# Hybrid streaming encoder on one core: the turned local kernel is loaded by SyncE, small state copies become maxima, the block diagonal is copied behind the local kernel

## The diff under test

Three edits, all in the SSM steps. The eight loads of the turned local kernel are issued by SP, in step m behind the loads of `inputs_by_time(m+1)`, and for step 7 behind the loads of `cv` and `ck`, that is ahead of the load of tile 37; SP waits there for the store of the local kernel to land. ACT no longer issues them, copies the local kernel and the block diagonal right behind `trig`, and only then does `y_copy` and the store. DVE makes the three small copies as maxima of a value with itself, the two of `fin` in the other order.

```diff
--- before.py
+++ after.py
@@ -613,6 +613,15 @@
                         sp.dma_start(u2[m % 2][r:r + 16], u_away[m, 64 * b:64 * b + 64, q * NB:(q + 1) * NB]
                                      .rearrange("(w k) c -> k w c", k=16)).then_inc(u_loaded[m % 2], 16)
 
+            def turned_by_time(m):
+
+                sp.wait_ge(t_stored, 16 * (m + 1))
+                for b in range(2):
+                    for q in range(SB):
+                        r = 64 * b + 16 * q
+                        sp.dma_start(t2[r:r + 16, :, 16 * q:CH], t_away[m, 64 * b:64 * b + 64, 0:CH - 16 * q]
+                                     .rearrange("(w k) c -> k w c", k=16)).then_inc(turned_loaded, 16)
+
             def outputs_by_channel(m):
 
                 sp.wait_ge(y_stored, 16 * (m + 1))
@@ -631,10 +640,12 @@
                     sp.wait_ge(u_stored, 16 * 8)
                     inputs_by_time(0)
                     inputs_by_time(1)
-                if t >= 19 and (t - 16) % 3 == 0:
+                if t >= 16 and (t - 16) % 3 == 0:
                     m = (t - 16) // 3
-                    sp.wait_ge(y_ps, m)
-                    inputs_by_time(m + 1)
+                    if m:
+                        sp.wait_ge(y_ps, m)
+                        inputs_by_time(m + 1)
+                    turned_by_time(m)
                 if t >= 20 and (t - 17) % 3 == 0:
                     outputs_by_channel((t - 17) // 3 - 1)
             for t0, name in ((T_PATT, "p_att"), (T_GLU, "w_glu"), (T_PSSM, "p_ssm"), (T_WOUT, "w_out"), (T_XK, "w_xk"),
@@ -656,6 +667,7 @@
                         sp.wait_ge(tab_ps, 16)
                         sp.dma_start(cv[:], a["cache_win_v"][0, 0].rearrange("w h d -> w (h d)")).then_inc(cache_loaded, 16)
                         sp.dma_start(ck[:], a["cache_win_k"][0, 0].rearrange("w h d -> w (h d)")).then_inc(cache_loaded, 16)
+                        turned_by_time(7)
                     if t0 == T_PATT and j == 3:
                         flat = "w h d -> w (h d)"
                         sp.wait_ge(va_cp, 3)
@@ -1095,17 +1107,6 @@
 
             whole_turns(1)
 
-            def turned_loads(m):
-
-                if m:
-                    act.wait_ge(y_ps, m)
-                act.wait_ge(t_stored, 16 * (m + 1))
-                for b in range(2):
-                    for q in range(SB):
-                        r = 64 * b + 16 * q
-                        act.dma_start(t2[r:r + 16, :, 16 * q:CH], t_away[m, 64 * b:64 * b + 64, 0:CH - 16 * q]
-                                      .rearrange("(w k) c -> k w c", k=16)).then_inc(turned_loaded, 16)
-
             def xm_copy(m):
 
                 act.wait_ge(x_tab, 2 * m + 2)
@@ -1161,21 +1162,18 @@
             def ssm_step(m):
 
                 trig(m + 1)
+                toep_copy(m)
+                xm_copy(m + 1)
                 if m:
                     y_copy(m - 1)
-                toep_copy(m)
                 store_toep(m)
                 for i, t in enumerate(SSM_SLABS[m]):
-                    if i == 1:
-                        turned_loads(m)
                     split_h(t + AHEAD, t + AHEAD)
                     if i == 1:
                         xt_copy(m + 1)
                         if m < 6:
                             whole_turns(m + 2)
                     z_out(t)
-                    if i == 0:
-                        xm_copy(m + 1)
                     if i == 1 and m < 6:
                         products(m + 2)
 
@@ -1201,7 +1199,6 @@
             store_toep(7)
             split_h(a35 + AHEAD, a35 + AHEAD)
             z_out(a35)
-            turned_loads(7)
             split_h(b35 + AHEAD, b35 + AHEAD)
             act.wait_ge(va_ps, 1)
             act.wait_ge(kx_ready, 2)
@@ -1828,9 +1825,11 @@
                 v.scalar_tensor_tensor(rot[:, 1], rot[:, 1], 2.0, ei[b][:], ALU.mult, ALU.mult)
                 seq(v.tensor_tensor(rot[:, 3], rot[:, 3], er[b][:], ALU.mult))
                 seq(v.tensor_tensor(hs[:, 1, :, 1:NB + 1], rot[:, 1], rot[:, 3], ALU.add))
-                v.tensor_copy(fin[:, :, PB * m:PB * m + PB, 0:1], hs[:, :, :, NBP:NBP + 1])
-                seq(v.tensor_copy(fin[:, :, PB * m:PB * m + PB, 1:2], hs[:, :, :, NB:NB + 1]))
-                v.tensor_copy(hs[:, :, :, NBP:NBP + 1], init[:, :, PB * m:PB * m + PB].unsqueeze(3)).then_inc(h_ready, 1)
+                ends = [hs[:, :, :, n:n + 1] for n in (NBP, NB)]
+                start = init[:, :, PB * m:PB * m + PB].unsqueeze(3)
+                v.tensor_tensor(fin[:, :, PB * m:PB * m + PB, 1:2], ends[1], ends[1], ALU.max)
+                seq(v.tensor_tensor(fin[:, :, PB * m:PB * m + PB, 0:1], ends[0], ends[0], ALU.max))
+                v.tensor_tensor(ends[0], start, start, ALU.max).then_inc(h_ready, 1)
 
             def last_gate():
```

## The program it belongs to

```python
def ssm_block(u, h_re, h_im, disc, c_re, c_im):
    ...
    bu_re = jnp.einsum('blgk,gpk->blgp', ug, bbar_re)
    bu_im = jnp.einsum('blgk,gpk->blgp', ug, bbar_im)
    ...
    _, _, s_re, s_im = lax.associative_scan(scan_combine, (a_re, a_im, bu_re, bu_im), axis=1)
    y = (jnp.einsum('blgp,gkp->blgk', s_re, c_re.astype(jnp.float32))
         - jnp.einsum('blgp,gkp->blgk', s_im, c_im.astype(jnp.float32)))
    return y.reshape(bsz, length, SSM_WIDTH), s_re[:, -1], s_im[:, -1]
```

## The kernel as it stood

| what | value |
| --- | --- |
| median of 3 runs | 1146.94 us (1146.49 to 1147.14) |
| the profiled execution, its own time | 1146.74 us |
| span of its trace | 1144.9 us |
| PE busy | 1126.8 us (98%) |
| PE weight loads busy | 1042.0 us (91%) |
| DVE busy | 726.6 us (63%) |
| ACT busy | 568.6 us (50%) |
| POOL busy | 246.4 us (22%) |
| mean granted TensorE clock | 0.995 of full speed |

### Its profile

How to read it: one execution, slowest core, us unless ns; L and a number is a source line. 1 busy time by engine, 2 the same in 40 slices (tenths; PEclk the granted TensorE clock), 3 DMA queues, 4 the chain that set the end, 5 groups by cost and what they waited for, 6 DMA issues and landing times.

```text
span 1144.9 us, 20106 instructions
## 1 busy us (share of the span) xinstructions
PE 1126.8 (98%) x8128; PEld 1042.0 (91%) x8128; DVE 726.6 (63%) x1186; ACT 568.6 (50%) x1073; POOL 246.4 (22%) x211
## 2 busy tenths in 40 slices
PE   9999999999999999999999999999999999999997
PEld 8999999999779999998889988889889889989986
DVE  6555898997784645554773453574859438626845
ACT  6563765653787533343664242454327415614642
POOL 1065887871110000000000000000044015013203
PEclk9999999999999999999999999999999999999999
DMA  8442435446102543354556103215332323242152
GB/s 216 134 144 78 107 101 164 140 137 178 49 2 89 183 131 91 117 170 115 171 160 213 64 20 116 68 45 177 94 88 77 111 74 82 86 129 62 55 178 83
DMA packets 154140, 128.75 MB, mean 112 GB/s; under 512 B 15712, under 2 KB 127264, under 8 KB 153728
## 3 DMA queue, kind: packets, MB, share of 16 engines
q1 hardware_dynamic: 142560, 114.76, 34.0%
q10 hardware_dynamic: 11488, 12.70, 3.2%
HBM read 110.73 MB, written 16.84 MB: 111 GB/s over the span
## 4 chain that ended last, share of the span: by engine, by line
PE 83%; ACT 6%; DVE 5%; issue 2%; ACTq 1%; POOL 1%; DMA 1%; DVEq 0%; SPq 0%; POOLq 0%
PE gp L2372 24%; PE gp L2778 14%; PE sp L2778 13%; PE gp L3091 6%; PE sp L3091 6%; PE gp L2855 4%; PE gp L2682 3%; PE gp L3044 2%; PE sp L3010 1%; ACT sc L1230 1%; PE sp L2682 1%; ACTq L1106 1%; PE sp L2882 1%; DVE wL L1638 1%; PE sp L2793 1%
## 5 line engine op out<-in xcount | busy, mean ns | idle before, releaser
L1638 DVE TENSOR_TENSOR wL<-wraw,wH 128x1024 fp32r<-128x1024 f32 x140 | 179.2, 1283 | 157.3 <-ACT wH L955 155.0
L955 ACT ACTIVATE wH<-wraw 128x1024 fp32r<-128x1024 f32 x140 | 147.5, 1055 | 220.7 <-PE sp L2778 49.5
L2372 PE MATMUL gp<-aH,wH 128*128 128x288 f32 (+2 forms) x800 | 174.7, 300 | 0.0
L2372 PE MATMUL gp<-aH,wL 128*128 128x288 f32 (+2 forms) x800 | 171.9, 297 | 0.0
L2372 PE MATMUL gp<-aL,wH 128*128 128x288 f32 (+2 forms) x800 | 171.9, 297 | 0.0
L902 POOL TENSOR_TENSOR comb<-wraw 128x512 f32<-128x512 f32 x12 | 16.2, 1351 | 648.7 <-DMA wraw<-in_w_ff 581.9
L2372 PEld LDWEIGHTS gp<-aH,wH 128*128 128x128 f32 x800 | 130.1, 190 | 2.2 <-issue 1.7
L2372 PEld LDWEIGHTS gp<-aL,wH 128*128 128x128 f32 x800 | 130.5, 190 | 0.0
L2372 PEld LDWEIGHTS gp<-aH,wL 128*128 128x128 f32 x800 | 130.3, 190 | 0.0
L2778 PE MATMUL gp<-wH,fH 128*128 128x512 f32 x208 | 81.2, 391 | 0.0
L2778 PE MATMUL gp<-wL,fH 128*128 128x512 f32 x208 | 81.0, 389 | 0.0
(11 more groups left out here) (530 smaller groups left out, 2813.8 us busy)
## 6 DMA issues: line engine op xcount, KB each, us to landing
wraw<-in_w_ff SPq DMA_DIRECT2D x64, 512.0 KB, 4.3
wraw<-in_w_in SPq DMA_DIRECT2D x36, 512.0 KB, 4.2
gates_scratch<-sq ACTq DMA_DIRECT2D x16, 288.0 KB, 2.1
gate<-gates_scratch SPq DMA_DIRECT2D x16, 288.0 KB, 4.3
wraw<-in_p_att SPq DMA_DIRECT2D x8, 512.0 KB, 4.1
wraw<-in_w_glu SPq DMA_DIRECT2D x8, 512.0 KB, 4.0
wraw<-in_p_ssm SPq DMA_DIRECT2D x8, 512.0 KB, 3.8
wraw<-in_w_out SPq DMA_DIRECT2D x8, 512.0 KB, 4.2
```

Of the source, the lines that this page charges most:

```text
L955: s_.activation(wH[s][:], wraw[w][:], ACT.Copy).then_inc(wh_done, 1)
L1638: v.tensor_tensor(wL[s][:], wraw[w][:], wH[s][:], ALU.subtract).then_inc(wl_done, 1)
L2372: last = mm(gp[:, b + h, 0:n], w[:, k, :], y[:, k, c0:c0 + n], start=(k == 0 and w is wH[s] and y is xh), stop=(k == KT - 1 and w is wL[s]))
```

## A guess before measuring

PE, busy 98% of the span, was taken as the bound, with DVE at its limit. Terms -0.6 + 3.64 + 1.99 = +5.03 us on the profiled 1146.74 gave 1151.8, as median 1152.0 us; range 1144.6 to 1154.0.

## Timing with the edit

Change in run time: +0.41%.

| | us |
|---|---|
| before, median of 9 runs on the same chips | 1146.49 (1144.65 to 1147.56) |
| changed kernel, median of 9 runs | 1151.22 (1148.01 to 1153.23) |
| ratio of after to before, 95% interval | 1.0041 (1.0031 to 1.0050) |
| profiled execution of after, its span | 1148.64, 1146.7 |
| mean granted clock of that execution | 0.995 |

The change costs 0.41%, or 4.7 us as a difference of the medians, against 5.0 in the prediction's sum. The two medians are comparable as they stand, but the two profiled executions are not: the one of after, 1148.64, is the second quickest of nine, and the runs of this kernel spread over 5.2 us. So the profile of a second series of the same kernel (experiment 1, 1153.98 us, at the other end) is read beside it.

The account below looks back on a forecast made before the run.

Parts of the forecast that it names:

- Maxima for copies: 0: DVE's small operations in the SSM steps: as maxima they wait for POOL as copies do, worth 0 us.
- Rival 2: DVE's small operations: maxima pass beside POOL, the step 2 stall goes (-3.64 us), total 1144.7 us; chance 0.13.
- The wait for `xm_copy`, -0.6: Step 6: PE's 0.6 us wait for `xm_copy` on ACT vanishes once ACT no longer issues the loads.
- The second stall, +3.64: Step 5: POOL, starting earlier, delays DVE's small operations; PE waits 1.96 us, 3.64 us with the clock.
- rival 1: Steps 4 and 5: no second stall, total 1148.3 us, or 1150.0 with clock loss in step 7; chance 0.24.
- the stall of step 2: Kernel before: PE's `outputs(2)` waits for DVE's last small copy, 1.96 us late plus 1.68 more, 3.64 us.
- Loads on SP in steps 0 to 6: 0: SP's queue, steps 0 to 6: eight issues delay the next tile's load, but it lands before ACT asks; 0 us.
- Step 7, +1.99: Step 7: tile 37 is issued behind SP's wait for the store, so ACT's copies and `last_turns` come 1.99 us late.
- Rival 3: Step 7 costs nothing: tile 37 lands early enough or `last_turns` doesn't wait for ACT's copies; total 1150.0 us; chance 0.07.
- rival 4: Neither second stall nor step 7 cost; the change only takes the 0.6 us, total 1146.3 us; chance 0.04.

Follow-up runs that it names:

- experiment 1: The changed kernel run once more with no edit, as a second series: 1153.3 us, ratio 1.0051 against the kernel before.
- experiment 4: Changed kernel with step 7 loads back on ACT and POOL's line 799 held until DVE's small operations are done: 1142.88 us, ratio 0.9971 against before.
- experiment 11: Changed kernel with step 7 loads on SP behind tile 37 and POOL held until DVE's small operations are done: 1143.28 us, ratio 0.9977 against before.
- experiment 2: Changed kernel with only the eight loads of step 7 back on ACT: 1147.16 us, ratio 1.0011 against before.
- experiment 9: Changed kernel with the loads of step 7 still on SP, but behind the issue of tile 37: 1147.18 us, ratio 1.0013 against before.
- experiment 3: Changed kernel with the three small copies of before in place of the maxima: 1149.87 us, ratio 1.0040 against before.
- experiment 12: Kernel before with only the three small operations of DVE made maxima as in the change: 1145.90 us, ratio 1.0002 against before.
- experiment 7: Kernel before with only the loads of steps 0 to 6 moved to SP: 1147.06 us, ratio 1.0010 against before.
- experiment 5: Kernel before with only the loads of step 7 moved to SP, ahead of tile 37: 1149.02 us, ratio 1.0024 against before.
- experiment 6: Kernel before with only POOL's line 799 held until DVE's states are ready: 1145.29 us, ratio 0.9997 against before.
- experiment 10: Kernel before with ACT's new order and POOL held until DVE's states are ready, all loads on ACT: 1144.23 us, ratio 0.9990 against before.
- experiment 8: Kernel before with only ACT's order changed, local kernel and block diagonal copied ahead of `y_copy`, loads on ACT: 1144.12 us, ratio 0.9986 against before.

## Afterwards

### Why the prediction was right, point by point

- **The verdict and the sum.** 1151.22 measured against 1152.0, with the named mechanisms, each shown by its removal: experiments 4 and 11 for the stalls, experiments 2 and 9 for step 7. That the sum came so near is luck in part: two of its terms were off by 1 to 2 us each, in opposite directions (below).
- **Maxima for copies: 0.** Right. 1.27 and 1.36 us against 1.27 and 1.37, and no change of time in experiments 3 and 12. Rival 2 falls. The Trainium skill, SBUF — State Buffer, section "Who interferes with whom", has a VectorE instruction with two SBUF inputs contend with a GpSimd instruction that reads SBUF; the trace agrees, down to 8 elements per partition, and the price was the rest of the POOL operation under way.
- **The wait for `xm_copy`, -0.6.** Right: gone in after and in experiment 7, with POOL's waits for the products.
- **The second stall, +3.64.** It came, for the reason given (POOL no longer waits for ACT and runs into the small operations), so rival 1 falls. Its step depends on what the step was silent about: the prediction let step 4 "just meet PE" because the stall of step 2 had set PE back by 3.64. Where the clock isn't lost behind step 2, PE is set back by the idle time alone, some 1.9 us, and step 4 is caught instead, with 1.58. Where it is lost (experiments 1, 2, 3 and 9), step 5 is caught, with 1.75 to 1.80 and the clock loss, as forecast; in experiment 1 DVE needs 241.09 - 219.66 = 21.43 us there, against the 21.41 taken from step 2.
- **Its size** is the term that was too large as a typical value. The kernels that hold both stalls but not the tail cost only +1.1 to +1.5 (experiments 2, 7 and 9), against 3.64 - 0.6 = 3.0. The reason is in the same step: nearly half of a stall's price of 3.64 is clock, and the clock is lost in some executions only. The price came from one profile, whose execution had lost it. Two stalls were worth 4.3 us in the median (experiments 2 and 4) and 3.9 (experiments 9 and 11), where the prediction's prices give 7.3; their idle time alone is 1.86 + 1.58 = 3.4. Of the 33 runs of experiments 2, 7 and 9, eight are above 1149.3 us, all at a mean granted clock of 0.994, and the other 25 lie at 1145.8 to 1148.3 at 0.995 to 0.998. The profiled runs of experiments 2 and 9, which lost the clock behind both stalls, are among the eight; that of experiment 7, which lost it behind neither, is among the 25. So losing it twice was the rarer case. That the runs without a profile divide by the same cause is an inference from these groups.
- **Loads on SP in steps 0 to 6: 0.** PE waited for them in no profile; what experiment 7 adds in waits is one more stall of DVE behind POOL (1.58 us), less the 0.6 for `xm_copy`.
- **Step 7, +1.99.** The chain was right link by link: tile 37 issued at 277.35 (forecast 276.94), ACT idle for it, split from 281.27 (281.44), `last_turns` at 283.90 (284.19). The size was 1.6 us of wait in after and in experiment 3, 1.9 in experiment 5, 2.9 in experiment 1, and the ratios put the whole at 2.8 to 4.6 (experiment 5; after and experiment 1 against experiment 2). In experiment 1, one of these four profiles, the clock was lost behind it, which the prediction had left out and kept for the range; the loss was 2.82 us there, not the 1.68 that the range allowed for it. A loss in part of the runs would bring the waits and the ratios together, but how many runs had it isn't known. So this term was too small by about what the second stall was too large, and the sum came out nearer than its terms.
- **The reordering of ACT** had no term of its own in the sum. By itself it is worth -1.6, which the prediction did not see, since it read ACT's earliness only as something to gain. Rival 3 falls with experiment 5 and the wait ahead of `last_turns`, rival 4 with that and the second stall.

A version faster than both kernels is the change with its loads of step 7 kept off SP's queue ahead of tile 37 and POOL held behind DVE's small operations: 1142.88 and 1143.28 us (experiments 4 and 11), 0.29% and 0.23% under before. The move of the loads is then worth having: the hold alone, in before, brings nothing (experiment 6), and the hold with ACT's order but all loads on ACT stays at 1144.23 (experiment 10).

### What to carry to other kernels

Before moving a waiting instruction to another queue, list what stands behind it there: the same eight loads cost about 3 us or more ahead of an urgent tile and nothing measurable one place later. Relieving an engine that is not the bound can move a third one onto the critical one: ask which waits go away, since such a wait may have been what kept the critical engine free. The small operations on the path that sets the end were priced here by what another engine did beside them, and rewriting them brought nothing, while a single wait that orders the two engines brought 4.3 us; it did so only where ACT had been relieved (experiments 4 and 6). Before taking the price of a stall from one profile, ask whether the clock loss behind it is there in every run.

### What the runs showed of the hardware that was not expected

- The lower of TensorE's two clock levels (1.2 and 2.4 GHz) follows a PE wait of 1.6 to 1.9 us in some executions and not in others. Of one program, the execution at 1148.64 us has the full clock behind waits of 1.86, 1.58 and 1.58 us, and the one at 1153.98 the lower one behind 1.86, 1.80 and 2.91. A loss costs 1.3 to 1.7 us behind `outputs`, and cost 2.8 behind `last_turns`. With the waits gone (experiments 4 and 11) the runs spread over 1.5 us instead of 5.2.
- At 40 to 48 us, where PE is busy without a gap, the granted clock was 1.00 in experiment 1, 0.72 and 0.85 in before, and 0.55 and 0.60 in after; DVE began step 1 at 124.24, 125.78 and 126.73 us. So up to 2.5 us between executions has nothing to do with the edits, and a profile has to be corrected for it before it is compared.
- The two go together. Nine profiles hold the stall of step 2. The three with 0.54 to 0.60 at 40 to 48 us (after, experiments 5 and 7) kept the full clock behind it; the six with 0.71 to 1.00 (before, experiments 1, 2, 3, 9 and 12) lost it. Why isn't shown.
- Putting more work ahead of ACT's products made the kernel faster (experiment 8, -1.6 us), by keeping POOL away from three operations of 0.17 us.
